# Ordered experts with pairs of wide experts, and other places for small work in the first block

## The diff under test

- The 32 experts make nine groups instead of eight. Groups 2 and 5 hold two experts each, and each expert of them takes two quarters, that is 64 tokens in a step. Group 5 has the two fullest of the sorted experts, group 2 the next two; the others follow in order, four to a group. The steps of a layer are counted anew, and each load waits for the matrix 22 places earlier in the list of all items.
- Branch ends: squares are summed half by half of a row, VectorE scales three of the four quarters, and there are fewer products that nobody reads.
- VectorE adds four of the squares in one reduction and TensorE sums the two halves with two products (`sum_halves`), at six of the seven places in the first block's layers where all features of the squares were summed with ones for the norms ahead of a branch or of the memory.
- The meta tokens are loaded early and turned ahead of the second layer's down projection, and the second block's first projection starts feature by feature. Orders of small work in the mixers change.

```diff
 
+        FIRST_OF = (0, 4, FIXED + 2, FIXED + 4, FIXED + 8, FIXED, FIXED + 12, FIXED + 16, FIXED + 20)
+        WIDE = (2, 5)
+        SIZES = [2 if g in WIDE else 4 for g in range(9)]
+        ITEMS = [(g, m) for g in range(9) for m in range(3 * SIZES[g])]
+
         def expert_slot(g, m):
...
+                    first = {1: [q0, S[0], S[1], q1, ("memT",)], 2: [S[0], S[1], q0, q1, ("mem",)], 3: [S[0], S[1], q0, q1], 4: S + [q0, q1]}[g]
+                    order += [*first, T[0], T[1], *(S[2:] if g < 4 else []), k0, V[0], V[1], *rot_q, k1, T[2], T[3], v0, *rot_k, V[2], V[3], v1]
                 elif g < 4:
-                    order += [S[0], S[1], q0, q1, T[0], k0, T[1], V[0], *rot_q, k1, V[1], v0, *rot_k, v1]
+                    order += [q0, S[0], S[1], q1, k0, T[0], T[1], k1, V[0], *rot_q, V[1], v0, *rot_k, v1]
                 else:
                     order += [S[0], S[1], q0, q1, T[0], k0, T[1], V[0], k1, V[1], v0, ("ss",), v1]
...
-                            if g >= FIXED // 4 and m == 0:
-                                if g == FIXED // 4:
-                                    sp.wait_ge(order_ready, l + 1)
-                                experts = [sp.value_load(order_i[0:1, 4 * g + j:4 * g + j + 1], min_val=0, max_val=NE - 1) for j in range(4)]
-                            expert_load(g, m, experts)
+                    waited, experts = set(), None
+                    for i in range(XS, len(ITEMS)):
+                        g, m = ITEMS[i]
+                        g0, m0 = ITEMS[i - XS]
+                        if not waited:
+                            sp.wait_ge(steps_ready, l + 1)
+                        if g >= FIXED // 4 and m == 0:
+                            if g == FIXED // 4:
+                                sp.wait_ge(order_ready, l + 1)
+                            at = FIRST_OF[g] - FIXED
+                            experts = [sp.value_load(order_i[0:1, at + j:at + j + 1], min_val=0, max_val=NE - 1) for j in range(SIZES[g])]
+                        if m0 < 2 * SIZES[g0] and (g0, "up") not in waited:
+                            last = sp.value_load(steps[0:1, l, g0 + 11:g0 + 12], min_val=0, max_val=1000)
+                            sp.wait_ge(loop_full[UP], up_use(last, l, 1))
+                            waited.add((g0, "up"))
+                        elif m0 >= 2 * SIZES[g0] and (g0, "down") not in waited:
+                            end = sp.value_load(steps[0:1, l, g0 + 1:g0 + 2], min_val=1, max_val=1000)
+                            sp.wait_ge(loop_full[ROWS[1]], row_use(end, l, 0))
+                            waited.add((g0, "down"))
+                        expert_load(g, m, experts)
                     if l == 0:
...
                                     rest_of(key, k)
+                                xh = high_src(k)
                                 at = k * 256 + nt * P
-                                last = split_products(ps[:, b, nt * S1:(nt + 1) * S1], (wh[:, at:at + P], wr[:, at:at + P]), src(k),
-                                                      start=(k == 0 and nt == 0), stop=(k == KT - 1 and nt == 1))
+                                o = ps[:, b, nt * S1:(nt + 1) * S1]
+                                nc.tensor.matmul(o, wh[:, at:at + P], xh, start=(k == 0 and nt == 0), stop=False)
+                                nc.tensor.matmul(o, wr[:, at:at + P], xh, start=False, stop=False)
+                    for key, (wh, wr), b in zip(keys, w, banks):
+                        for nt in range(2):
+                            for k in (2 * q, 2 * q + 1):
+                                at = k * 256 + nt * P
+                                last = nc.tensor.matmul(ps[:, b, nt * S1:(nt + 1) * S1], wh[:, at:at + P], src(k)[1],
+                                                        start=False, stop=(k == KT - 1 and nt == 1))
                         if q == KT // 2 - 1:
                             last.then_inc(full[b], 1)
...
+                last.then_inc(full[b], 1)
+
+            def sum_halves(n, place):
+
+                b = begin("norm", n)
+                for a in range(2):
+                    pe.wait_ge(sq_summed, 2 * place + a + 1)
+                    last = nc.tensor.matmul(ps[:, b, 0:S1], ones[:, :], sq_sum[:, a, :], start=(a == 0), stop=(a == 1))
                 last.then_inc(full[b], 1)
...
-                hold_clock(begin("yt", l, "xo", 0), 3)
+                hold_clock(begin("yt", l, "xo", 0), 2)
                 turn_branch("xo", l, 0)
-                hold_clock(begin("g", l, 0), 5)
+                hold_clock(begin("g", l, 0), 2)
                 turn_branch("xo", l, 1)
-                hold_clock(begin("g", l, 0), 6)
+                hold_clock(begin("g", l, 0), 4)
                 src = u_tiles(p0 + 1, u_of)
                 for c in range(11):
                     if c == 0:
-                        project_together([("g", l, 0), ("u", l, 0)], src)
...
-                        sum_squares(n0 + 4, pre_sq, 2 * (p0 + 1), 2, S1)
+                        sum_halves(n0 + 4, p0 + 1)
...
+                if l:
+                    pe.wait_ge(meta_in, 16)
+                    b = begin("metaT")
+                    for k in range(KT):
+                        last = nc.tensor.transpose(ps[:, b, 16 * k:16 * k + 16], meta_rows[:, k * P:(k + 1) * P], ident[0:16, 0:16])
+                    last.then_inc(full[b], 1)
...
-                after = ("metaT",) if l else ("qk", 1, 0)
-                hold_clock(begin("yt", l, "d", 0), 3)
+                after = ("proj", 0, "iq", 0) if l else ("qk", 1, 0)
+                hold_clock(begin("yt", l, "d", 0), 2)
                 turn_branch("d", l, 0)
-                hold_clock(begin(*after), 5)
+                hold_clock(begin(*after), 2)
                 turn_branch("d", l, 1)
-                if l == 0:
-                    hold_clock(begin(*after), 6)
-            pe.wait_ge(meta_in, 16)
-            b = begin("metaT")
-            for k in range(KT):
-                last = nc.tensor.transpose(ps[:, b, 16 * k:16 * k + 16], meta_rows[:, k * P:(k + 1) * P], ident[0:16, 0:16])
-            last.then_inc(full[b], 1)
-
+                hold_clock(begin(*after), 3)
             def project2(key, slot, at, step, dst_n=S2):
 
                 b = begin(*key)
                 for k in range(KT):
+                    if key == ("proj", 0, "iq", 0) and k % 2 == 0:
+                        pe.wait_ge(h_ready, 21 + k // 2)
                     last = nc.tensor.matmul(ps[:, b, 0:S2], ring[:, slot, at + k * step:at + k * step + P], hT[:, k, :],
                                             start=(k == 0), stop=(k == KT - 1))
...
                 if l == 0:
-                    hold_clock(begin("proj", 0, "iq", 0), 14)
-                    pe.wait_ge(h_ready, 24)
                     pe.wait_ge(meta_ready, 1)
                 else:
...
+                    same = 4 // SIZES[g]
                     b = begin_l(UP, up_use(s, l, 0))
                     for k in range(KT):
                         if k % 4 == 0:
@@ -1763,7 +1828,7 @@
 
                             last = nc.tensor.matmul(ps[32 * j:32 * j + 32, b, :].rearrange("p (a n) -> p a n", a=2),
                                                     x_g[:, k, 32 * j:32 * j + 32],
-                                                    expert_weights(g, 2 * j, 2).rearrange("p (a k n) -> p k a n", a=2, k=KT)[:, k],
+                                                    expert_weights(g, 2 * (j // same), 2).rearrange("p (a k n) -> p k a n", a=2, k=KT)[:, k],
                                                     start=(k == 0), stop=(k == KT - 1))
                     last.then_inc(loop_full[b], 1)
...
-                    for m in (8, 10):
+                    for m in range(2 * SIZES[g], 3 * SIZES[g], 2):
                         pe.wait_ge(expert_in[pair_of(g, m)], expert_count(l, g, m))
                     pe.wait_ge(ehidT_ready, s + 1)
                     for a in range(2):
@@ -1784,7 +1849,7 @@
                             for j in range(4):
                                 at = f * DM + a * 512
                                 last = nc.tensor.matmul(ps[32 * j:32 * j + 32, b, :], e_hidT[:, f, 32 * j:32 * j + 32],
-                                                        expert_weights(g, 8 + j)[:, at:at + 512], start=(f == 0), stop=(f == 1))
+                                                        expert_weights(g, 2 * SIZES[g] + j // same)[:, at:at + 512], start=(f == 0), stop=(f == 1))
                         last.then_inc(loop_full[b], 1)
...
-                    b0, b1 = (filled(name, l, 2 * t + n) for n in range(2))
-                    y = ps[:, b0:b1 + 1, :]
-                    out = y_tok[:, t, :].rearrange("p (n c) -> p n c", n=2)
-                    nc.scalar.activation(out, y, ACT.Square, accum_out=y_sum[:, t:t + 1])
                     if name == "d" and t == 0:
                         act.wait_ge(late_ready, 4 * l + 4)
```

(94 more changed lines are left out.)

145 lines of the change are left out of this document (81 added, 64 removed).

## The program it belongs to

```python
def first_block(...):
    for i in range(DEPTH):                      # DEPTH = 2
        u = rms_norm(h, mix_pre_g[i])
        y = ...                                 # dilated, then differential attention
        h = h + rms_norm(y, mix_post_g[i])
        u = rms_norm(h, mem_pre_g[i])
        y = memory_cross_attention(u, rms_norm(mem, mem_kv_g[i]), x_wq[i], x_wkv[i], x_wo[i])
        h = h + rms_norm(y, mem_post_g[i])
        u = rms_norm(h, ffn_pre_g[i])
        y = swiglu_ffn(u, w_gate_up[i], w_down[i])
        h = h + rms_norm(y, ffn_post_g[i])

def hier_moe(h, w_grp, b_grp, w_rtr, b_rtr, w1, w3, w2):
    ...                                         # one group of 8 experts, then 2 experts in it
    combine = jnp.sum(jax.nn.one_hot(expert_id, N_EXPERTS, dtype=F32) * gate[..., None], axis=1)
    hid = jax.nn.silu(jnp.einsum('td,edf->tef', t, w1)) * jnp.einsum('td,edf->tef', t, w3)
    y = jnp.einsum('tef,efd->td', hid * combine[..., None].astype(hid.dtype), w2)

def second_block(...):
    h = jnp.concatenate([meta, x], axis=1)      # 272 tokens
    for l in range(DEPTH):
        mix = jnp.concatenate([deltanet_group(...), dsa_group(...)], axis=-1) @ w_out[l]
        h = layer_norm(DEEPNORM_ALPHA * h + mix, ln1_g[l], ln1_b[l])
        ffn = hier_moe(h, ...)
        h = layer_norm(DEEPNORM_ALPHA * h + ffn, ln2_g[l], ln2_b[l])
```

## The kernel as it stood

| what | value |
|---|---|
| median of 3 runs | 2090.48 us (2078.68 to 2090.94) |
| profiled execution | 2087.53 us, span 2085.4 us |
| TensorE (PE) busy | 1908.7 us, 92% |
| VectorE, ScalarE, GpSimd busy | 962.0, 729.3, 702.0 us |
| moved by DMA | 396.75 MB, mean 190 GB/s |
| chain that ended last | PE 73%, DMA 8%, DVE 6%, SPq 4% |

### Profiler output for the unedited kernel

One profiled execution on the slowest core, in us unless ns is written; L12 is line 12 of the kernel. 1 busy time (PEld: TensorE's weight loads), 2 busy tenths in 40 slices (PEclk: granted clock), 3 DMA queues, 4 the chain that ended last, 5 costly groups with the idle time before them and its releaser, 6 DMA issues.

```text
span 2085.4 us, 34142 instructions
## 1 busy us (share of the span) xinstructions
PE 1908.7 (92%) x12885; PEld 1505.6 (72%) x12889; DVE 962.0 (46%) x1942; ACT 729.3 (35%) x1154; POOL 702.0 (34%) x552
## 2 busy tenths in 40 slices
PE   7989999999999999999998988885799999889966
PEld 6778989988888999987776874432478678644424
DVE  6462436634652446613765364331348653643322
ACT  5655444335555344332233221221132232222212
POOL 6457747885676647860002100000000030000000
PEclk9999999999999999999999999997899999999988
DMA  7335435553335345535321077899734202677993
GB/s 240 102 101 163 141 121 183 189 194 122 125 119 183 120 144 191 187 126 184 122 81 61 2 302 286 328 418 421 291 137 162 74 28 111 259 324 318 387 420 141
DMA packets 172759, 396.75 MB, mean 190 GB/s; under 512 B 20271, under 2 KB 114882, under 8 KB 147782
## 3 DMA queue, kind: packets, MB, share of 16 engines
q1 hardware_dynamic: 169302, 390.20, 50.8%
q0 software_dynamic: 3312, 4.55, 0.7%
HBM read 398.96 MB, written 3.28 MB: 193 GB/s over the span
## 4 chain that ended last, share of the span: by engine, by line
PE 73%; DMA 8%; DVE 6%; SPq 4%; ACT 3%; DVEq 2%; issue 2%; ACTq 1%; POOL 0%; POOLq 0%
PE ps L1046 11%; PE ps L1047 11%; PE ps L1048 10%; PE ps L1371 9%; PE ps L1764 6%; DMA weight_ring<-in_w 5%; SPq L953 3%; PE ps L1786 2%; PE ps L1544 2%; DVEq L2313 2%; PE ps L1133 1%; PE ps L1207 1%; DMA last_pair<-in_w 1%; PE ps L1618 1%; PE ps L1143 1%
## 5 line engine op out<-in xcount | busy, mean ns | idle before, releaser
L2263 POOL TENSOR_TENSOR weight_ring<-weight_ring 128x512 fp32r<-128x512 f32 x460 | 629.3, 1401 | 292.1 <-ACT weight_ring L1861 274.5
L1046 PE MATMUL ps<-weight_ring 128*128 128x256 f32 (+1 forms) x1648 | 497.9, 302 | 8.3 <-DVE acts L2387 5.3
L1047 PE MATMUL ps<-acts,weight_ring 128*128 128x256 f32 x1216 | 344.1, 283 | 0.0
L1048 PE MATMUL ps<-weight_ring 128*128 128x256 f32 x1216 | 341.4, 281 | 0.0
L1046 PEld LDWEIGHTS ps<-weight_ring 128*128 128x128 f32 x1648 | 312.4, 190 | 27.9 <-issue 18.2
L1861 ACT ACTIVATE weight_ring<-weight_ring 128x2048 fp32r<-128x2048 f32 x126 | 238.5, 1910 | 136.7 <-PE ps L1048 129.3
L1047 PEld LDWEIGHTS ps<-acts,weight_ring 128*128 128x128 f32 x1216 | 231.2, 190 | 1.7 <-issue 1.4
L1048 PEld LDWEIGHTS ps<-weight_ring 128*128 128x128 f32 x1216 | 232.2, 191 | 0.0
L1371 PE MATMUL ps<-acts,weight_ring 128*128 128x272 f32 x896 | 213.6, 397 | 1.4 <-ACTq L2210 1.4
L1371 PEld LDWEIGHTS ps<-acts,weight_ring 128*128 128x128 f32 x896 | 171.2, 192 | 39.5 <-issue 2.4
L2291 POOL CAST row_of<-slot_token 128x1 uint32 (+1 forms) x23 | 4.2, 184 | 549.8 <-DVE slot_token L2962 549.8
(11 more groups left out here) (501 smaller groups left out, 3542.2 us busy)
## 6 DMA issues: line engine op xcount, KB each, us to landing
weight_ring<-in_w SPq DMA_DIRECT2D x112, 1024.0 KB, 18.9
weight_ring<-in_w_gate_up SPq DMA_DIRECT2D x44, 1024.0 KB, 5.1
weight_ring<-in_w_in SPq DMA_DIRECT2D x16, 2048.0 KB, 8.9
acts<-in_w SPq DMA_DIRECT2D x32, 1024.0 KB, 23.0
weight_ring<-in_w_down SPq DMA_DIRECT2D x22, 1024.0 KB, 4.9
weight_ring<-in_x_wkv SPq DMA_DIRECT2D x16, 1024.0 KB, 5.3
spare<-in_w SPq DMA_DIRECT2D x16, 1024.0 KB, 26.1
h_area<-in_w SPq DMA_DIRECT2D x16, 1024.0 KB, 25.4
```

The lines of the kernel that those rows point to most:

```text
L1046: nc.tensor.matmul(o, wh, xh, start=start, stop=False)
L1047: nc.tensor.matmul(o, wh, xr, start=False, stop=False)
L1048: return nc.tensor.matmul(o, wr, xh, start=False, stop=stop)
L2263: nc.gpsimd.tensor_tensor(r12(w), w, r12(high[:, n % HIGH, part]).bitcast(F32), ALU.subtract).then_inc(rest_ready, 1)
```

## Forecast, written ahead of the run

Expert loops were taken as bound by loads waiting for places, the first block by TensorE. Terms 28 + 13 + 7 + 3 + 2 = 53 us, kept as 50, gave 2040 us, range 2018 to 2066 us.

## On the chip

Run time went down by 2.9%.

| kernel | median, us | range, us | profiled execution, us | span, us |
|---|---|---|---|---|
| before | 2086.14 (4 runs) | 2078.68 to 2090.94 | 2087.53 | 2085.4 |
| after | 2026.17 (4 runs) | 2023.65 to 2027.32 | 2025.08 | 2022.9 |

The ratio is 0.9714 with a 95% interval of 0.9677 to 0.9751: 60 us less. The forecast was 2040 us, with a range of 2018 to 2066 us.

A forecast was written before the change was run, and what follows sets the result against it.

The forecast's parts named there:

- The expert loops: Expert loops of both layers: halved blocks and later fullest experts let steps run while loads continue; 14 us each, 28 us.
- The added squares: First block, six places: two products instead of eight save 2.6 us each, less some waiting for VectorE; 13 us.
- The allowance for waiting: Unsized deduction for waiting on VectorE, taken from 2.6 us at six places to give 13 us.
- The mixers' orders: Changed orders of small work in the mixers, claimed to give 2 us; the least certain term.
- The start of the second block: Meta load of 8.49 us and idle products of 7.93 us; the residual must be finished anyway, so 7 us go.
- Branch ends: Three exposed branch ends, with squares by halves and fewer idle products, give 1 us each.
- The way to a slower kernel: Expert loops: two more unhidden steps per layer, four of 17.5 us, take back 70 us: 2135 us; slower by over 1% 0.03.

## Review

### Why the prediction was right, and which term was too small

The time fell by 60 us to 2026.17 us; forecast were 50 us and 2040 us, and the measured time lies in the range. The parts have the causes that were forecast, but not all of the sizes. Three were put back one at a time: the expert loops, whose loads no longer stop, are worth 20 us and are the main cause; the added squares are worth 15 us and the first mixer's orders 14 us, each known to a few us. The two traces add 10 us for the start of the second block and 4 us for the branch ends, and take off 6.7 us lost in the second layer's mixer: 56 of the 60 us.

- **The expert loops, forecast 28 us.** The step was that a group of several steps holds its 12 places for weight matrices, that loads wait, and that the backlog is paid at the end, with as many steps as before. This held. The transfers fell to 174 GB/s at 1340 to 1360 us of the kernel before, and SyncE, which issues the loads, waited up to 33.2 us at a time for TensorE to finish with a group; after the change the rate stayed at 420 GB/s and more there and the longest wait in the same part of the first loop was 11.4 us. Both kernels have 21 steps. With the loop of before put back into the changed kernel, the pause came back (190 GB/s) and the kernel took 2046.3 us, 20 us more. This is the largest single part of the outcome: pairs of wide experts release their places sooner, so loads need not stop. Exchanging two groups of four in the kernel before gave 2079.8 us and only moved the pause; so the halved groups do it, not the later place alone. In the changed kernel with the fullest pair first, the time was 2034.9 us: the first loop was as short, the second 6.9 us longer. The later place is worth that much, in one layer. The size fell short of 28 us: the two loops are 26 us shorter by the traces and 24 us longer again when put back. The mean rate of 329 GB/s, from which the step was read, also holds the start of the loop (128 GB/s for 20 us), which is slow in the changed kernel too.
- **The added squares, forecast 13 us.** With eight products put back at six places the kernel took 2040.9 us, 14.7 us more. A sum fell from 3.6 to 1.0 us, and VectorE's reductions, 2.0 us each, were off the path. The allowance for waiting was not needed.
- **The mixers' orders, forecast 2 us: the term that was mis-sized.** It was called the least certain one. With the first mixer's orders alone put back the kernel took 2039.9 us, 13.8 us more. The prediction saw that TensorE sets the end in the first block and named no gap in it; TensorE was busy for 176.6 of the first 199.6 us, and waited 7.4 us for the rotated queries and keys and 4.5 us for the softmax. The new orders let its waits on VectorE for these two shrink to 2.6 us; with the orders put back they were 14.3 us. The gaps had a second price: in the kernel before, the window of 40 to 60 us, behind a gap of 3.88 us that ends at 43 us, has a granted clock of 0.83. The Trainium skill says, under "TensorE: Matmul & The Clock Gate", Part 1, that idleness drops the array to half its clock and activity releases it; the trace agrees on the stretch behind that gap. The clock has two levels, 1.2 and 2.4 GHz, so 0.83 is a mean of both. After the change it is 1.00 there, and with the orders put back it is 0.83 again: 0.17 of 20 us, some 3.4 us of the 13.8. The kernel before also shows 0.91 at 140 to 160 us; this did not come back with the orders, so they are not shown to be its cause.
- **In the second layer's mixer the changes cost time**, which the prediction did not foresee. Its stretch grew by 6.7 us. Putting TensorE's order back took 3.0 us off it and left the whole at 2022.8 us, the same ratio as with the change. The rest of the loss has no tested cause.
- **The start of the second block, forecast 7 us.** From the last product of the first block to the first one with the narrow weights (small_w) it took 21.2 us before and 10.8 after, a gain of 10.4 us, read from the two traces and not tried alone. The meta load of 8.49 us and the products of 7.93 us that nobody reads are gone from the chain; what remains is the load of these weights, still issued only when the first block's last product is done, for which TensorE waits 2.42 us.
- **Branch ends, forecast 3 us.** From the first of the products that nobody reads to the next sum of squares the three exposed ends took 19.3, 19.4 and 19.3 us before and 17.9, 17.9 and 18.4 us after: 4 us, again by the traces alone.
- **The way to a slower kernel** was two more steps in each layer. The steps stayed at 10 and 11: what the fullest experts lost in blocks, the added group took back. In the first loop three steps of the fullest group (1320.2, 1337.1 and 1354.1 us) became two of the fullest pair (1350.9 and 1367.9 us).

So the mechanisms that were told acted, and the orders gave some 12 us more than forecast because the term was sized without the waits in that mixer. That the sum still came within 14 us of the time is in part luck: a smaller gain of the loops and the loss in the second layer's mixer, which nobody forecast, take back about as much as the orders added.

### What to carry to other kernels

Where weights stream through a ring of places, look for stretches in which the transfer rate falls while the compute engine is fully busy; a group that holds fewer places for fewer steps cured them here although the number of steps stayed. An engine that shows 92% busy over the span can still hold a stage with gaps, and each gap may cost again in the clock, so size an order by the waits of its own stage. Work of an engine that is off the path can be nearly free while it has slack: here 23 us on VectorE bought 15 us on TensorE.

### What the runs showed of the hardware

The loads of the expert weights, 1 MB each in up to 22 places, ran at 420 to 423 GB/s for more than 100 us on end. The Trainium skill states under "DMA: Bandwidth & Descriptors", "Where 436 GB/s comes from", a ceiling of 435 GB/s at the on-chip memory's ports, a measured 425 GB/s for one large transfer, and a limit of about 358 GB/s for each of the two cores at a stack of main memory, which it says binds for loads from there. With one core at work here the first two agree, and on the third the measurement decides: the sustained rate lies 62 GB/s above it.

A reduction of four rows of 256 on VectorE (1,024 elements of each partition, read across the rows) took 1.99 us. And in the second layer's mixer of the changed kernel the granted clock fell to a mean of 0.68 at 598 to 608 us, although the rows count TensorE as busy for all 10 us there and for the 10 us before. The rows show there sixteen records of products with weights of only 8 rows (L1360, 4.66 us from 598.95 us) and, behind them, full-size products of 0.41 us each instead of 0.28.
